# Turning the solved triangular systems on TensorE instead of VectorE, with two scalings moved to GpSimd

### What is the reference?

```python
def rwkv7_step(state, inp):
    r_t, w_t, k_t, v_t, a_t, b_t = inp
    sa = jnp.einsum('bhvk,bhk->bhv', state, a_t)
    state = (state * w_t[:, :, None, :] + sa[..., None] * b_t[:, :, None, :]
             + v_t[..., None] * k_t[:, :, None, :])
    return state, jnp.einsum('bhvk,bhk->bhv', state, r_t)
...
    seqs = (tm(r_h), tm(w_h), tm(k_h), tm(v_h), tm(-kk), tm(kk * a_h))
    _, y = lax.scan(rwkv7_step, jnp.zeros((B, H, N, N), f32), seqs)
```

### Which lines change?

The transpose on VectorE goes away. TensorE turns XT instead, with the helper turn that the kernel already uses for the systems ahead of the solve: 32 x 4 small matmuls against the identity, into banks 2 and 3, behind the key-value products and ScalarE's copies of the first four banks. ScalarE copies bank 2 and VectorE bank 3 into inv, and the products with the inverse wait for both copies. The scalings of K and of A by rest go from VectorE to GpSimd, which does them as soon as rest is there and the unscaled K and A have been read.

```diff
--- before.py
+++ after.py
@@ -2446,8 +2446,12 @@
                                               start=True, stop=True, tile_position=(c * C, c * C))
                 shared.up(mm)
 
+            pe.wait_ge(kv_out.sem, CH)
+            pe.wait_ge(solved.sem, 1)
+            turn(lambda c, t: XT[chunk(c), :, t])
             pe.wait_ge(kv_out.sem, CT)
-            pe.wait_ge(solved.sem, 1)
+            pe.wait_ge(in_act.sem, 2)
+            pe.wait_ge(in_dve.sem, 2)
             w2(0, 6)
             w1(0, range(CH), 0)
             pe.wait_ge(a_state.sem, NT)
@@ -2524,6 +2528,8 @@
             for n, T, c in steps:
                 act.wait_ge(kv.sem, T + 1)
                 kv_out.up(nc.scalar.copy(KV[:, n], kit.bank[n][:, :]))
+            act.wait_ge(turned_s.sem, 3)
+            in_act.up(nc.scalar.copy(inv[:, :, 0:16], flipped(2)))
             act.wait_ge(a_state.sem, NT)
             def evacuate(n, dst, src):
                 act.wait_ge(made.sem, n)
@@ -2589,17 +2595,14 @@
                 step(tt(terms[:, 0:i + 1, 0:n], XT[:, 0:i + 1, i].unsqueeze(2).to_broadcast([P, i + 1, n]),
                         sy[:, i, i + 1:].unsqueeze(1).to_broadcast([P, i + 1, n]), mul))
                 ins = tt(later, later, terms[:, 0:i + 1, 0:n], add)
-                step(ins)
+                if n > 1:
+                    step(ins)
+                else:
+                    solved.up(ins)
                 if i in (4, 10):
                     mask(GK, grams_k, masked_k, i // 10)
-                if i == 14:
-                    for T in range(NT):
-                        dve.wait_ge(exped.sem, 14 + 2 * T)
-                        k_state.up(tt(K[:, T], K[:, T], rest[:, T], mul))
-
-            solved.up(nc.vector.transpose(inv.rearrange("p u t -> p t u"), XT.rearrange("p j t -> p t j")))
-            for T in range(NT):
-                a_state.up(tt(A[:, T], A[:, T], rest[:, T], mul))
+            dve.wait_ge(turned_s.sem, 4)
+            in_dve.up(nc.vector.tensor_copy(inv[:, :, 16:], flipped(3)))
             dve.wait_ge(a_state.sem, NT)
             def evacuate(n, dst, src):
                 dve.wait_ge(made.sem, n)
@@ -2663,6 +2666,13 @@
             cleared.up(nc.gpsimd.memset(XT, 0.0))
             pool.wait_ge(cleared.sem, 1)
             cleared.up(nc.gpsimd.memset(slot(4)[:, 0:C * C:C + 1], 1.0))
+            for T in range(NT):
+                pool.wait_ge(exped.sem, 14 + 2 * T)
+                pool.wait_ge(k_scaled.sem, T + 1)
+                k_state.up(nc.gpsimd.tensor_tensor(K[:, T], K[:, T], rest[:, T], ALU.mult))
+            for T in range(NT):
+                pool.wait_ge(a_scaled.sem, T + 1)
+                a_state.up(nc.gpsimd.tensor_tensor(A[:, T], A[:, T], rest[:, T], ALU.mult))
             pool.wait_ge(within_out.sem, 4 * NT)
             cleared.up(nc.gpsimd.memset(Y[chunk(0), 0, :], 0.0))
```

### What does the profiler show before the change?

The page is one execution under the profiler, slowest core; times in us unless marked ns, Lnnn a source line. Parts: engine busy times, 40 slices in busy tenths (PEclk is TensorE's granted clock), DMA queues, the critical chain, the costliest instruction groups (busy, mean ns, idle before and its releaser), DMA issues. The chain is left out here.

```text
span 3079.5 us, 38159 instructions
## 1 busy us (share of the span) xinstructions
PE 2486.8 (81%) x14718; PEld 1709.6 (56%) x14718; DVE 1726.1 (56%) x3088; ACT 1140.6 (37%) x2320; POOL 606.7 (20%) x523
## 2 busy tenths in 40 slices
PE   5767788887777588888877799857998997874899
PEld 3546333333223333333322599845997997664898
DVE  3234866667644686666665444342554545567454
ACT  3132444444333343344433333332333333333332
POOL 0001444454441254444444000000000000010000
PEclk8877999999998799999999899976998998986899
DMA  9745999999996599999999255421453554202453
GB/s 387 292 170 199 419 421 422 421 421 421 418 422 241 212 420 421 421 421 421 420 418 422 109 186 183 144 95 34 164 182 138 191 179 151 71 4 85 142 188 112
DMA packets 122858, 815.24 MB, mean 265 GB/s; under 512 B 14559, under 2 KB 21127, under 8 KB 26844
## 3 DMA queue, kind: packets, MB, share of 16 engines
q0 software_dynamic: 73728, 536.90, 42.0%
q1 hardware_dynamic: 48988, 276.47, 25.1%
HBM read 812.21 MB, written 1.11 MB: 264 GB/s over the span
## 5 line engine op out<-in xcount | busy, mean ns | idle before, releaser
L1269 PE MATMUL bank<-rows,diag 128*128 128x512 f32 x2048 | 995.7, 619 | 261.7 <-ACT diag L1332 261.4
L1451 DVE CUSTOM_DVE_ANT_0 rows<-rows,h 128x1024 f32<-128x1024 f32 x512 | 623.1, 1226 | 425.0 <-DMA rows<-in_peer_rows,idx 421.5
L1269 PEld LDWEIGHTS bank<-rows,diag 128*128 128x128 f32 x2048 | 363.6, 193 | 814.7 <-ACT diag L1332 522.5
L1219 POOL DMA_INDIRECT rows<-in_peer_rows,idx x512 | 595.1, 1162 | 1098.9 <-PE bank L1269 686.8
L1655 DVE TENSOR_TENSOR low<-weight_ring,high 128x2048 fp32r<-128x2048 f32 x132 | 301.5, 2291 | 275.5 <-ACT high L1630 275.5
L1587 PE MATMUL bank<-hT_high,low 128*128 128x256 f32 x1408 | 402.7, 286 | 0.0
L1587 PE MATMUL bank<-hT_low,high 128*128 128x256 f32 x1408 | 402.1, 286 | 0.0
L1587 PE MATMUL bank<-hT_high,high 128*128 128x256 f32 x1408 | 401.9, 285 | 0.0
L1323 ACT ACTIVATE picks<-picks 128x1 f32<-128x1 f32 x512 | 103.6, 202 | 737.5 <-DVE picks L1451 731.8
L1630 ACT CAST high<-weight_ring 128x2048 fp32r<-128x2048 f32 x132 | 250.4, 1902 | 264.1 <-PE bank L1587 132.1
L1587 PEld LDWEIGHTS bank<-hT_high,low 128*128 128x128 f32 x1408 | 274.1, 195 | 7.4 <-DVE low L1655 4.5
(11 more groups left out here) (429 smaller groups left out, 3270.3 us busy)
## 6 DMA issues: line engine op xcount, KB each, us to landing
weight_ring<-in_ffn_w_gate SPq DMA_DIRECT2D x44, 1024.0 KB, 4.9
weight_ring<-in_ffn_w_up SPq DMA_DIRECT2D x44, 1024.0 KB, 4.9
weight_ring<-in_ffn_w_down SPq DMA_DIRECT2D x44, 1024.0 KB, 4.9
mod_ring<-in_mod_w SPq DMA_DIRECT2D x40, 1024.0 KB, 7.9
weight_ring<-in_peer_w_q SPq DMA_DIRECT2D x16, 1024.0 KB, 6.4
weight_ring<-in_attn_w_in SPq DMA_DIRECT2D x12, 1024.0 KB, 4.9
weight_ring<-in_mod_w SPq DMA_DIRECT2D x8, 1024.0 KB, 16.8
rows<-in_peer_rows,idx POOLq DMA_INDIRECT x512, 15.1
```

Of the source, the lines that this page charges most:

```text
L1219: nc.gpsimd.indirect_dma_start(ring[:, s], None, dram["peer_rows"], bass.IndirectOffsetOnAxis(ap=idx[:, T, n:n + 1], axis=0)).then_inc(row ...
L1269: mm = nc.tensor.matmul(bank[:, :], diag[:, j % DIAG_SLOTS], ring[:, j % ROW_SLOTS, D + half * 512:D + (half + 1) * 512], start=(hh == 0 a ...
L1451: dotted.up(nc.vector.tensor_tensor_reduce(out=ring[:, s, 0:D], in0=ring[:, s, 0:D], in1=h[:, T], scale=1.0, scalar=0.0, op0=ALU.mult, op1 ...
```

### What were the times without the change?

| | |
|---|---|
| median of 3 runs | 3083.53 us (3081.31 to 3083.68) |
| the profiled execution | 3081.31 us, span 3079.5 us |
| busy: PE, PEld | 2486.8 us (81%), 1709.6 us (56%) |
| busy: DVE, ACT, POOL | 1726.1 us (56%), 1140.6 us (37%), 606.7 us (20%) |
| the stretch of the change | about 2715 to 2765 us of the span |

### Did it help?

Slower: a run takes 0.60% more time than it did.

The changed kernel takes 3100.01 us (median of 7 runs, 3092.58 to 3103.17) against 3081.31 us of the kernel before (7 runs, 3072.24 to 3086.90). The ratio is 1.0060, 95% interval 1.0042 to 1.0078: slower by 18.5 us, with an interval of 13 to 24 us. The forecast was 3089.5 us, between 3086.0 and 3092.5.

The account below looks back on a forecast made before the run. VectorE was taken not to be the bound; TensorE's turn lands on the path: 2755.35 + 4.3 + 3.6 = 2763.2, with the copy 2763.9 against 2757.49, +6.4, taken as +6.0: 3089.5 us, between 3086.0 and 3092.5.

Parts of the forecast that it names:

- Where VectorE has time to spare: Between the solve and line 2416: VectorE isn't the bound, so transpose (2.06 us) and scalings leave some eight microseconds of slack.
- The price of the turn: On TensorE behind the key products: 4.3 us matmuls, two pauses of about 1.8 us, VectorE's copy 0.69 us; +6.4 us.
- an allowance for the clock: At line 2416, granted clock 0.50: a busier TensorE could get some time back, so +6.0 us instead of +6.4.
- The scalings on GpSimd: Four GpSimd products of 2.35 us from about 2730 are done by 2740, long before their readers.

### Why was the prediction wrong?

**The main cause.** Measured was a loss of 18.5 us (13 to 24). It comes from GpSimd's products, which hold up VectorE's solve until TensorE waits for it, and from the turn itself. In the traces the change lengthens the stretch from the start of the solve to the first addition to the state from 45.2 to 59.1 us, +13.9. The turn on TensorE costs about 6 us by itself: with the turn alone, the scalings left on VectorE, the stretch is 51.5 us. The larger part, about 8 us, is the held solve: with the turn and the scalings on GpSimd, but the four bonus products (later GpSimd work that waits for the scaled A) held back until the solve is done, the stretch is 51.3 us; released as in the change, 59.1 us. Of the 18.5 us, some 4.6 lie outside the stretch: 2.9 us of them show behind it in the profile, but that part varies by as much among the traces (314.8 to 317.7 us), so no cause is given for it, and the interval covers it.

**Where VectorE has time to spare: right.** The forecast said that VectorE's transpose ends 7.8 us before its readers start, and that taking work off it gains nothing. It had that time: with the turn alone the solve was over 7.5 us before TensorE's products of keys and values, behind which the turn stands.

**The price of the turn: right in its sum, in part by luck.** The forecast put down 4.3 us of matmuls, two issue pauses of 1.8 us and a copy of 0.69 us, behind the products of keys and values, together +6.4 us and, with an allowance for the clock, +6.0. With the turn alone it took 6.7 us with pauses of 0.85 and 1.43 us, and the stretch grew by 6.3 us. The products with the inverse began only 5.1 us later than before, counted from the start of the solve, where the forecast had 6.4. Pauses that it hadn't forecast made up for it, 0.43 us in the products with the inverse and 1.64 us (0.94 before) in the state's first products. The allowance of 0.4 us for a better clock came to nothing: the first 128 records of the products with the inverse took 3.70 us without their pause, in a stretch with a granted clock of 0.54, against 3.64 us at 0.50 before. The timed runs give +4 us (0 to 9), which agrees.

**The scalings on GpSimd: this is the step that failed.** The forecast took four products of 2.35 us, saw that they would be done by 2740 us of the trace, long before anyone reads them, and booked nothing. It asked when their results are needed and not what runs beside them. What it booked at nothing cost, with the bonus products that the early A set free, about 8 us of the stretch. In the changed kernel each of the four products of the solve that met a scaling took 2.22 to 2.45 us and not about 0.42. That is 9.5 us for 1.7 us of work, 7.9 us lost, of which the 2.4 us of K's scaling that left VectorE gave back a part. The Trainium skill, page "SBUF — State Buffer", section "Who interferes with whom", states that a VectorE instruction with two inputs in SBUF contends with a GpSimd instruction that reads SBUF; its section "Summary: rules for kernel authors" states that the one that issues second is blocked until the other is finished. The trace agrees for these four: each began 0.3 to 0.4 us after a GpSimd product had begun, and ended 0.2 to 0.3 us after that product did. It differs for one product that the bonus products held later: that one had begun 0.72 us before the GpSimd product, and was held all the same.

**What the earlier scaling releases: missed altogether.** The four bonus products on GpSimd wait for the scaled A. Before, A was scaled behind the solve, and so they ran behind it too. With A scaled early they ran inside the solve, and four more of its products took 3.30, 2.39, 2.39 and 2.37 us and not about 0.36 each: 9.0 us more. But the early A alone did not bring them there. GpSimd first clears a tile once ScalarE has copied out the products within a chunk; that clearing began 28.0 us after the start of the solve, and 28.5 us after it in the kernel before, whose solve was over after 28.0 us. Only because the scalings had already delayed the solve was it still running then. (This is read from the two traces; no run scales A early without delaying the solve.) The first hold, by the scalings, fitted into VectorE's spare time; the second, by the bonus products, went over it. The solve took 42.7 us against 28.0, and TensorE stood idle for 8.42 us in front of the turn.

**The two parts apart.** The scalings on GpSimd without the turn lengthen the stretch by 8.5 us and the time by 6 us (2 to 10): VectorE's transpose then starts at 2758.88, and TensorE waits 8.41 us for it. So in the traces either part of the change alone lengthens the stretch, and together they lose nearly the sum (6.3 + 8.5 against 13.9 us); by the timed runs alone, the loss of the turn is not set apart from nothing.

### What carries over to other kernels?

Before moving a VectorE operation to an idle GpSimd, look at what VectorE does in that time: here each GpSimd product of 2.3 to 2.5 us cost a chain of short two-input products about 2.1 us. Ask also what the earlier result sets free, and what a delayed chain now runs into; work that was kept apart by a late input can land in the worst place, and one explicit wait took back 7.8 us of the stretch here. An engine's spare time is a budget: a hold of 7.9 us, eased by the 2.4 us of work that had left the engine, was free; 16.9 us was not.

### What did the runs show of the hardware that was not expected?

- GpSimd and VectorE took turns, one product each, in both groups of four: behind every GpSimd product of 2.3 to 2.5 us exactly one product of the solve got through, and the next met the next GpSimd product, though GpSimd's ran back to back.
- GpSimd's memset didn't hold up VectorE: with the bonus products held back, products of the solve took 0.38 us beside it. The Trainium skill, page "SBUF — State Buffer", section "Who interferes with whom", states that a GpSimd instruction that only writes SBUF doesn't contend with such a product, and the trace agrees. But where a GpSimd product was ready behind the memset, a VectorE product that began 0.75 us before the memset's end took 3.30 us (3.25 us in the kernel with the scalings alone moved): it waited through the rest of the memset and the whole product behind it. It had begun 0.72 us before that GpSimd product, so here the one that began first was held. Why it was held so early wasn't tried.
- A VectorE copy from PSUM took its usual 0.69 us while a GpSimd product ran (with the bonus products held back).
